# Stick-breaking attention: heads worked in pairs of 768 columns, and the sums over later keys as rounded high and low parts

**Profiler page.** How to read it: one execution, slowest core, us unless ns; L and a number is a source line. 1 busy time by engine, 2 the same in 40 slices (tenths; PEclk the granted TensorE clock), 3 DMA queues, 4 the chain that set the end, 5 groups by cost and what they waited for, 6 DMA issues and landing times.

```text
span 928.8 us, 16916 instructions
## 1 busy us (share of the span) xinstructions
PE 905.7 (98%) x6817; PEld 853.2 (92%) x6817; DVE 649.8 (70%) x1024; ACT 499.6 (54%) x732; POOL 299.3 (32%) x243
## 2 busy tenths in 40 slices
PE   8999999999989999989999999999999999999996
PEld 8999997788879987779999999999999998989996
DVE  5786666889785789865876676897735745656643
ACT  5644445664875669865444453343536336585632
POOL 8433322473111332113433218976003000223310
PEclk9999999999999999999999999999999999999998
DMA  9886436344414443445785535544664552525411
GB/s 247 234 224 181 181 106 240 121 140 169 147 60 150 143 134 112 145 117 153 183 225 187 182 137 182 178 146 178 236 217 164 209 182 91 181 92 181 165 41 46
DMA packets 123587, 148.72 MB, mean 160 GB/s; under 512 B 9562, under 2 KB 79103, under 8 KB 123519
## 3 DMA queue, kind: packets, MB, share of 16 engines
q1 hardware_dynamic: 121472, 145.63, 48.6%
q0 software_dynamic: 464, 1.02, 0.4%
q10 hardware_dynamic: 1582, 1.12, 0.4%
HBM read 146.70 MB, written 1.05 MB: 159 GB/s over the span
## 4 chain that ended last, share of the span: by engine, by line
PE 66%; DVE 9%; ACT 4%; POOL 1%; issue 1%; ACTq 0%; POOLq 0%; DVEq 0%
PE acc L1772 48%; PE aux L1772 17%; DVE wlo L931 2%; DVE wlo L952 1%; ACT work L705 1%; POOL sqy L1686 1%; ACT work L707 1%; DVE work L1270 1%; ACT work L720 1%; PE aux L2144 1%; DVE arena L1039 0%; DVE sqy L1130 0%; DVE hf L1140 0%; ACT arena L748 0%; ACT whi L491 0%
## 5 line engine op out<-in xcount | busy, mean ns | idle before, releaser
L931 DVE TENSOR_TENSOR wlo<-raw,whi 128x2048 fp32r<-128x2048 f32 (+5 forms) x114 | 273.5, 2421 | 81.7 <-ACT whi L483 79.7
L1772 PE MATMUL acc<-xh,whi 128*128 128x256 f32 x1128 | 321.7, 285 | 1.1 <-ACT arena L748 0.6
L1772 PE MATMUL acc<-xh,wlo 128*128 128x256 f32 x1128 | 319.1, 283 | 0.0
L1772 PE MATMUL acc<-xl,whi 128*128 128x256 f32 x1128 | 319.1, 283 | 0.0
L483 ACT ACTIVATE whi<-raw 128x2048 fp32r<-128x2048 f32 (+5 forms) x115 | 197.9, 1745 | 88.5 <-PE acc L1772 51.4
L1772 PEld LDWEIGHTS acc<-xh,whi 128*128 128x128 f32 x1128 | 215.9, 191 | 3.0 <-issue 1.6
L1772 PEld LDWEIGHTS acc<-xl,whi 128*128 128x128 f32 x1128 | 216.0, 191 | 0.0
L1772 PEld LDWEIGHTS acc<-xh,wlo 128*128 128x128 f32 x1128 | 215.9, 191 | 0.0
L1772 PE MATMUL aux<-yh,whi 128*128 128x256 f32 x288 | 82.3, 286 | 2.0 <-DVE stat L1274 2.0
L1772 PE MATMUL acc<-whi,xh 128*128 128x512 f32 (+1 forms) x208 | 81.4, 391 | 1.6 <-DVE arena L1039 0.5
L1772 PE MATMUL aux<-yl,whi 128*128 128x256 f32 x288 | 81.5, 283 | 0.0
(11 more groups left out here) (348 smaller groups left out, 1726.7 us busy)
## 6 DMA issues: line engine op xcount, KB each, us to landing
raw<-in_a_w_in SPq DMA_DIRECT2D x52, 512.0 KB, 6.7
raw<-in_sb_w_in SPq DMA_DIRECT2D x48, 512.0 KB, 5.5
raw<-in_b_w_in SPq DMA_DIRECT2D x36, 512.0 KB, 5.4
raw<-in_pool_w_in SPq DMA_DIRECT2D x32, 512.0 KB, 5.4
raw<-in_a_w_out SPq DMA_DIRECT2D x16, 512.0 KB, 4.9
raw<-in_pool_w_out SPq DMA_DIRECT2D x16, 512.0 KB, 5.7
raw<-in_sb_w_out SPq DMA_DIRECT2D x16, 512.0 KB, 5.2
raw<-in_b_w_out SPq DMA_DIRECT2D x8, 512.0 KB, 5.0
```

Of the source, the lines that this page charges most:

```text
L931: TT(wlo[b][:, lo:hi], (raw_third if third else raw[b])[:, lo:hi], whi[b][:, lo:hi].bitcast(F32), ALU.subtract).then_inc(lo_ready, 1)
L1772: return nc.tensor.matmul(out_, lhsT, rhs, start=start, stop=stop, skip_group_check=True)
```

**Old kernel.**

- time, median of 3: 932.44 us (931.11 to 932.61)
- profiled execution, span: 928.8 us
- TensorE busy: 905.7 us (98%)
- VectorE busy: 649.8 us (70%)
- ScalarE busy: 499.6 us (54%)
- GpSimd busy: 299.3 us (32%)
- mean granted TensorE clock: 0.997 of full speed

**Reference program.**

```python
def stick_breaking_attention(q, k, v):
...
        z = jnp.einsum('bhqd,bhkd->bhqk', qb, kb) * scale
...
        mask = k_pos[None, :] < q_pos[:, None]
        log_beta = jax.nn.log_sigmoid(z)
        log_om = jnp.where(mask, jax.nn.log_sigmoid(-z), 0.0)
        later = lax.cumsum(log_om, axis=3, reverse=True) - log_om
        a = jnp.where(mask, jnp.exp(log_beta + later), 0.0)
        outs.append(jnp.einsum('bhqk,bhkd->bhqd', a, vb))
...
def stick_breaking_mixer(u, w_in, w_out):
...
    y = o * jax.nn.silu(z)
    return y @ w_out
```

**Patch.** The loop goes over 8 pairs of heads and a last step instead of 16 heads and two. Mask, Abs, Exp, Ln, softplus, subtraction and the last Exp work on 768 columns of two heads. The softplus is then split: ScalarE copies it rounded (`lpair_hi`), VectorE subtracts to get the rest (`lpair_lo`), and TensorE sums both parts with triangle and ones that are rounded too. In step p TensorE does the scores of pair p, half a unit, the sums of pair p-1, the other half, and the values of pair p-1. The softplus of pair p is formed in step p itself, behind two quarters of the weight split, and the gates of two heads follow one another. The new tiles lie over storage that earlier layers no longer use.

```diff
+        W768 = 2 * W384
+        sums_r = at("sums_r", [P, 2 * P], F32R, stick_at)
+        zpair = [at(f"zpair{i}", [P, W768], F32, stick_at + 4 * (T + W768 * i)) for i in range(2)]
+        lpair = [at(f"lpair{i}", [P, W768], F32, stick_at + 4 * (T + W768 * (2 + i))) for i in range(2)]
+        lpair_lo = [at(f"lpair_lo{i}", [P, W768], F32R, stick_at + 4 * (T + W768 * (2 + i))) for i in range(2)]
+        lpair_hi = at("lpair_hi", [P, W768], F32R, stick_at + 4 * (T + W768 * 4))
...
@@ -877,29 +886,37 @@
             split(S0 + 6)
             values(vS, S0 + 5, 0, 1)
             nc.scalar.preload_act_table_set("natural_log_exp_and_others")
-            for i in range(HEADS + 1):
-                if i in FILLED:
-                    kind, n = FILLERS[FILLED.index(i)]
+            A(sums_r[:, :], cst[:, C_ONE:C_TRI + P], ACT.Copy).then_inc(sem("sums_ready"), 1)
+            for p in range(HEADS // 2 + 1):
+                if 2 * p in FILLED:
+                    f = FILLED.index(2 * p)
+                    kind, n = FILLERS[f]
                     if kind == "v":
-                        values(vS, S0 + 6 + FILLED.index(i), n, 1)
-                if i < HEADS:
-                    z, l = work[:, i % 2, :], work[:, 2 + i % 2, :]
-                    act.wait_ge(sem("zs_ready"), i + 1)
+                        values(vS, S0 + 6 + f, n, 1)
+                if p < HEADS // 2:
+                    z, l = zpair[p % 2][:, :], lpair[p % 2][:, :]
+                    act.wait_ge(sem("zs_ready"), p + 1)
+                    if p >= 2:
+                        act.wait_ge(sem("c_psum"), p - 1)
                     me.link(A(l, z, ACT.Abs))
                     me.link(A(l, l, ACT.Exp, scale=-1.0))
                     A(l, l, ACT.Ln, bias=1.0).then_inc(sem("ln_ready"), 1)
-                if i < 14:
-                    split_quarter(S0 + 7 + i // 2, i % 2 * 2)
-                if 1 <= i <= HEADS:
-                    h = i - 1
-                    act.wait_ge(sem("expo_ready"), h + 1)
-                    if h >= 2:
-                        act.wait_ge(sem("sb_pv"), h - 1)
-                    A(work[:, 4 + h % 2, :], work[:, h % 2, :], ACT.Exp).then_inc(sem("a_ready"), 1)
-                if i < 14:
-                    split_quarter(S0 + 7 + i // 2, i % 2 * 2 + 1)
-                if i - 1 in FILLED and FILLERS[FILLED.index(i - 1)][0] == "z":
-                    n = FILLERS[FILLED.index(i - 1)][1]
+                if p < 7:
+                    split_quarter(S0 + 7 + p, 0)
+                    split_quarter(S0 + 7 + p, 1)
+                if p:
+                    act.wait_ge(sem("expo_ready"), p)
+                    A(zpair[(p - 1) % 2][:, :], zpair[(p - 1) % 2][:, :], ACT.Exp).then_inc(sem("a_ready"), 1)
+                if p < HEADS // 2:
+                    act.wait_ge(sem("sp_ready"), p + 1)
+                    if p:
+                        act.wait_ge(sem("c_psum"), p)
+                    A(lpair_hi[:, :], lpair[p % 2][:, :], ACT.Copy).then_inc(sem("sp_high"), 1)
+                if p < 7:
+                    split_quarter(S0 + 7 + p, 2)
+                    split_quarter(S0 + 7 + p, 3)
+                if 2 * p in FILLED and FILLERS[FILLED.index(2 * p)][0] == "z":
+                    n = FILLERS[FILLED.index(2 * p)][1]
                     silu(32 + 4 * n, 4, 9 + n)
                     nc.scalar.preload_act_table_set("natural_log_exp_and_others")
             split(S0 + 14)
@@ -1502,39 +1519,58 @@
             take(S0 + 4, 32, "z_raw")
             split(S0 + 6)
             dve.wait_ge(sem("stick_in"), 16)
-            for i in range(HEADS + 3):
-                if 1 <= i <= HEADS:
-                    h = i - 1
-                    dve.wait_ge(sem("ln_ready"), h + 1)
-                    l = work[:, 2 + h % 2, :]
-                    STT(l, work[:, h % 2, :], 0.0, l, ALU.max, ALU.add).then_inc(sem("sp_ready"), 1)
-                if i in FILLED:
-                    kind, n = FILLERS[FILLED.index(i)]
+            def stick_gate(h):
+
+                dve.wait_ge(sem("sb_pv"), h + 1)
+                dve.wait_ge(sem("z_ready"), 5 + h // 4)
+                dve.wait_ge(sem("yl_ready"), gate_n[0])
+                TT(ytmp[:, :], acc[:, h % 2, 0:T], arena[:, 32 + h, :], ALU.mult).then_inc(sem("y_ready"), 1)
+                gate_n[0] += 1
+
+            def masked(p):
+
+                dve.wait_ge(sem("z_psum"), p + 1)
+                for z, m in ((slice(0, T), slice(0, 2 * T)), (slice(T, W384), slice(2 * T, W768))):
+                    bias = mask[:, z].rearrange("p (h q) -> p h q", h=1)
+                    ins = TT(zpair[p % 2][:, m].rearrange("p (h q) -> p h q", h=2), aux[:, 0:2, z],
+                             bias.broadcast_to([P, 2, bias.shape[2]]), ALU.add)
+                ins.then_inc(sem("zs_ready"), 1)
+
+            for p in range(HEADS // 2 + 1):
+                if 2 * p in FILLED:
+                    f = FILLED.index(2 * p)
+                    kind, n = FILLERS[f]
                     if kind == "z":
-                        take(S0 + 6 + FILLED.index(i), 32 + 4 * n, "z_raw", s=1)
-                if i < HEADS:
-                    dve.wait_ge(sem("z_psum"), i + 1)
-                    if i >= 2:
-                        dve.wait_ge(sem("a_ready"), i - 1)
-                    TT(work[:, i % 2, :], aux[:, i % 2, 0:W384], mask[:, :], ALU.add).then_inc(sem("zs_ready"), 1)
-                if i == HEADS + 2:
-                    split(S0 + 14)
-                if 1 <= i < 15:
-                    split_quarter(S0 + 7 + (i - 1) // 2, (i - 1) % 2 * 2)
-                if 1 <= i <= HEADS:
-                    h = i - 1
-                    dve.wait_ge(sem("c_psum"), h + 1)
-                    TT(work[:, h % 2, :], work[:, h % 2, :], aux[:, 2 + h % 2, 0:W384], ALU.subtract)\
+                        take(S0 + 6 + f, 32 + 4 * n, "z_raw", s=1)
+                if p < HEADS // 2:
+                    masked(p)
+                if p >= 2:
+                    stick_gate(2 * p - 4)
+                    stick_gate(2 * p - 3)
+                if p < 7:
+                    split_quarter(S0 + 7 + p, 0)
+                    split_quarter(S0 + 7 + p, 1)
+                if p < HEADS // 2:
+                    l = lpair[p % 2][:, :]
+                    dve.wait_ge(sem("ln_ready"), p + 1)
+                    dve.wait_ge(sem("zs_ready"), p + 1)
+                    STT(l, zpair[p % 2][:, :], 0.0, l, ALU.max, ALU.add).then_inc(sem("sp_ready"), 1)
+                if p:
+                    z = zpair[(p - 1) % 2][:, :]
+                    dve.wait_ge(sem("c_psum"), p)
+                    TT(z, z, aux[:, 2:4, :].rearrange("p b c -> p (b c)")[:, 0:W768], ALU.subtract)\
                         .then_inc(sem("expo_ready"), 1)
-                if i >= 3:
-                    h = i - 3
-                    dve.wait_ge(sem("sb_pv"), h + 1)
-                    dve.wait_ge(sem("z_ready"), 5 + h // 4)
-                    dve.wait_ge(sem("yl_ready"), gate_n[0])
-                    TT(ytmp[:, :], acc[:, h % 2, 0:T], arena[:, 32 + h, :], ALU.mult).then_inc(sem("y_ready"), 1)
-                    gate_n[0] += 1
-                if 1 <= i < 15:
-                    split_quarter(S0 + 7 + (i - 1) // 2, (i - 1) % 2 * 2 + 1)
+                if p < HEADS // 2:
+                    dve.wait_ge(sem("sp_high"), p + 1)
+                    dve.wait_ge(sem("sp_ready"), p + 1)
+                    TT(lpair_lo[p % 2][:, :], lpair[p % 2][:, :], lpair_hi[:, :].bitcast(F32), ALU.subtract)\
+                        .then_inc(sem("sp_low"), 1)
+                if p < 7:
+                    split_quarter(S0 + 7 + p, 2)
+                    split_quarter(S0 + 7 + p, 3)
+            split(S0 + 14)
+            stick_gate(14)
+            stick_gate(15)
             split(S0 + 15)
 
             renorm(6, None)
@@ -2293,23 +2329,51 @@
                 if kt == 3 and half == 1:
                     ins.then_inc(unit_done, 1)
 
-            for i in range(HEADS + 2):
-                if i < HEADS and i % 2 == 0:
-                    if i:
-                        pe.wait_ge(sem("zs_ready"), i)
-                    for h in (i, i + 1):
-                        mm(aux[:, h % 2, 0:T], k(h)[:, 0:P], q(h), True)
-                    for h in (i, i + 1):
-                        mm(aux[:, h % 2, T:W384], k(h)[:, P:T], q(h)[:, P:T], True).then_inc(sem("z_psum"), 1)
-                if 1 <= i <= HEADS:
-                    h = i - 1
-                    pe.wait_ge(sem("sp_ready"), h + 1)
+            ones_r, tri_r = sums_r[:, 0:P], sums_r[:, P:2 * P]
+
+            def pair_scores(p):
+
+                if p:
+                    pe.wait_ge(sem("zs_ready"), p)
+                for h in (2 * p, 2 * p + 1):
+                    mm(aux[:, h % 2, 0:T], k(h)[:, 0:P], q(h), True)
+                for h in (2 * p, 2 * p + 1):
+                    ins = mm(aux[:, h % 2, T:W384], k(h)[:, P:T], q(h)[:, P:T], True)
+                ins.then_inc(sem("z_psum"), 1)
```

(77 more changed lines are left out.)

**Outcome.** Run time went up by 1.6%.

The changed kernel takes 947.21 us (median of four runs, 946.55 to 947.75) against 932.51 us before: 14.7 us more, a ratio of 1.0161 with a 95% interval of 1.0149 to 1.0173. The profiled execution has a span of 945.6 us, against 928.8 us; the one before was the fastest of its four (931.11 us), so the two profiles differ by 16.8 us, a little more than the medians.

A forecast was written before the change was run, and what follows sets the result against it. It took the alternating VectorE and ScalarE turn, not TensorE, to bound the changed kernel: 7.5 us for five pairs, 6.8 for the sixth, some 6 for evacuations, sum 20 us, a little off for overlaps; 951 us, range 942 to 958.

The forecast's parts named there:

- That TensorE bounds the loop before, and not after: Loop of head pairs: TensorE busy throughout before, VectorE and ScalarE with slack; after the change TensorE doesn't stay the bound.
- The length of the round, estimated at 16.8 us: One turn of VectorE and ScalarE per pair, each waiting for the other, handoffs included: about 16.8 us.
- not 1.1: Softplus on 768 columns on VectorE, entered in the turn at 1.1 us, from an estimated 0.95 to 1.1 us.
- Five pairs, forecast 1.5 us longer each by the round, 7.5 us: Five pairs with half a unit multiplied per head: the turn exceeds their 15.3 us by 1.5 us each, 7.5 us.
- evacuations at 6 us more: Three evacuations of two 0.69 us VectorE operations in the turn, two like them on ScalarE behind a SiLU: some 6 us.
- The sixth pair, forecast 6.8 us longer beside the short output work: Pair beside the output units, 10.0 us before, with quarters still to split: 6.8 us more by the turn.
- the forecast's terms make 20: Sum of the predicted losses over the pairs: 20 us, with a little taken off for overlaps possibly missed.
- The first pair, called even: First pair, and likewise the last without quarters: predicted to come out about even.
- The strongest other case, that the round overlaps and 7 us are kept (925 us): Loop: turns overlap, TensorE stays busy and keeps the rounded sums' 7 us, 925 us; chance of faster 0.09.

**Why the prediction was right, and which of its terms was too large.**

**The forecast was slower, 951 us with a range of 942 to 958; measured were 947.2 us, 14.7 us above the time before.** The cause is the one it named: in the new order VectorE and ScalarE wait for each other in one round per pair of heads. VectorE forms the mask; ScalarE takes Abs, Exp and Ln and two high quarters of the weight split (rounded copies); VectorE takes two low quarters (what the copies leave), softplus and subtraction; ScalarE takes Exp, the softplus's high part and two high quarters; VectorE takes two low quarters. With nothing changed but two low quarters moved behind the subtraction on VectorE, the kernel took 933.05 us: 14.2 of the 14.7 us (13.6 by the ratios to the kernel before) are the price of that order.

**That TensorE bounds the loop before, and not after.** Right. It waited 15.8 us in the loop after, against 0.5 us before. Putting the sums back to float32, which gives TensorE more work and takes one copy from ScalarE, made the kernel 6.6 us faster (940.63 us). With the round broken, the same step made it 1.95 us slower (935.00 against 933.05 us).

**The length of the round, estimated at 16.8 us.** Too large by 1.3 us: the shortest rounds took 15.49 us. The softplus on 768 columns adds 0.87 us to the round, not 1.1, and on each engine an operation that doesn't need the result of the one before it starts before the end that the profile shows for that one: the high part began at 832.38 us, while Exp, begun at 831.63 us, ran 0.84 us, to 832.47 us. That is 0.09 us, at about ten places of a round. The Trainium skill says the same of ScalarE ("ScalarE: Activation LUTs", What ACT_TABLE_LOAD costs): activations that follow each other overlap by about 93 ns.

**Five pairs, forecast 1.5 us longer each by the round, 7.5 us, and evacuations at 6 us more.** The first is the mis-sized term. The periods of the five were 16.69, 17.60, 15.49, 19.13 and 15.49 us after, and 15.61, 15.63, 15.03, 15.61 and 15.03 before: 7.5 us more in all, not 13.5. Five rounds of 15.49 us are only 0.5 us more than the 76.9 us that the five pairs took before. The evacuations cost about what was estimated, 6.6 us in all: 1.2 us in each of three of these pairs on VectorE, and behind a SiLU on ScalarE 1.5 us in one of them and 1.5 us in the sixth. The rest of the 7.5 us is the clock, below. That the five came to the very 7.5 us that the round was to cost is chance.

**The sixth pair, forecast 6.8 us longer beside the short output work.** The way was right, the closeness is luck: from the mask of pair 6 to that of pair 7 it took 16.96 us, where it was 9.90 us before, 7.06 us more. The round makes 5.6 us of this (15.49 against 9.90 us), and 1.5 us are the value copies behind a SiLU that the forecast had counted apart. The round makes most of its loss in this one pair, because its length doesn't depend on how much TensorE work stands beside it. The six pairs together are 14.55 us longer, where the forecast's terms make 20. The first pair, called even, was 1.4 us longer and the end 0.6 us; with 0.2 us ahead of the loop that makes the 16.8 us between the two profiles.

**What was not foreseen: the clock.** After its longest waits TensorE ran its next products slowly (48 of them in 8.52 and 7.49 us, where 48 took 6.01 us at a granted clock of 1.00), and in two pairs the subtraction waited for sums that came late:

```profile
813.95 0.95 DVE L1561 TENSOR_TENSOR zpair<-zpair,aux 128x768 f32<-128x768 f32 x1 [0.83 <-PE aux L1808]
...
848.57 0.95 DVE L1561 TENSOR_TENSOR zpair<-zpair,aux 128x768 f32<-128x768 f32 x1 [0.88 <-PE aux L1808]
```

This is 1.7 of the 14.55 us, a consequence of the round and not a second cause. It made up for a part of the length that the round was given too much, and so brought the time nearer to the forecast.

**The strongest other case, that the round overlaps and 7 us are kept (925 us).** It didn't come about in any order that was run. The sums of a pair do take less, 0.95 us instead of two times 0.88 us, 0.81 us per pair. But the two-engine round did not overlap, and where it was broken a longer round through all three engines was left, in which TensorE waited 6.9 us. With the two low quarters moved alone the kernel stood at 933.05 us, and with the SiLU moved into ScalarE's idle time as well at 930.20 us, 0.9991 of the kernel before (0.9981 to 1.0001). In that last kernel TensorE still waits 2.8 us for evacuations, and 2.0 us in the last pair, where the whole chain of one pair stands ahead of its values. What would free these wasn't tried.

**What to carry to other kernels.**

Where two engines with slack pass work to each other, add up one full round through both programs in their order and hold it against the bounding engine's period: busy shares of 69% and 53% said nothing of it. Then look for work in the round that nobody in it waits for (here two low quarters ahead of the softplus) and put it behind the operation that the other engine is waiting for. A waiting engine's releaser names where the delay arrives, not where it arises: most of TensorE's idle time was put down to value copies, and moving the SiLU ahead of them gave back 5 us, moving VectorE's order 14 us.

**What the runs showed of the hardware.**

TensorE's clock fell after single gaps of 3 to 4 us. These are two groups of 48 products of a weight unit after such a gap in the kernel after, and one after a gap of 0.5 us in the kernel with VectorE's order changed alone (start, duration, from the chain in order of time):

```profile
804.46 8.52 PE acc L1808 x48
...
840.11 7.49 PE acc L1808 x48
```

```profile
786.46 6.01 PE acc L1808 x48
```

The granted clock over the first two stretches, by the view of stretches (the third number from the end of each line):

```profile
804.40:813.00 8.60, 8.54 (x49) 8.54 (x50) 4.80 (x8) 4.42 (x5) 2.25 (x4) 0.66 0.66 241
...
840.00:847.60 7.60, 7.49 (x49) 7.50 (x50) 3.57 (x4) 4.36 (x6) 1.16 (x3) 0.78 0.58 225
```

0.66 and 0.78 are mixtures of the two levels, 1.2 GHz (0.5) and 2.4 GHz: in the timeline of the first stretch products of 256 columns start 0.21 us apart up to 810 us and 0.12 us apart behind it. Before the two stretches TensorE had stood idle 3.09 and 3.71 us. The Trainium skill ("TensorE: Matmul & The Clock Gate", What's actually happening) has the same two levels. The rows show the price, 2.5 and 1.5 us a time. After a shorter gap it went both ways: with VectorE's order changed alone, 48 products after a gap of 1.87 us took 7.49 us as well (granted clock 0.78 from 832.80 to 840.40 us), while after a second gap of 1.87 us in the same run the clock stayed at 1.00 (865.60 to 868.80 us).

The rounded sums of a pair, 2048 columns in two parts, took 0.95 us, where 512 columns of float32 took 0.88 us for each head; two rounded parts thus cost 0.54 of the float32 product.
